# Decode keys turned by VectorE from pages gathered in the dense stage, in place of turns on TensorE

**Profile.** How to read it: one execution, slowest core, us unless ns; L and a number is a source line. 1 busy time by engine, 2 the same in 40 slices (tenths; PEclk the granted TensorE clock), 3 DMA queues, 4 the chain that set the end, 5 groups by cost and what they waited for, 6 DMA issues and landing times.

```text
span 1393.7 us, 19523 instructions
## 1 busy us (share of the span) xinstructions
PE 1345.1 (97%) x6994; PEld 1115.1 (80%) x6994; DVE 956.1 (69%) x923; ACT 797.3 (57%) x789; POOL 100.9 (7%) x128
## 2 busy tenths in 40 slices
PE   8799999989999999979999999999999999999995
PEld 6799999978767777568888888888888888888884
DVE  6534343455365444257888988888888888898886
ACT  4423232334555333136777777777777777777773
POOL 3100000002200000120001001010010010100101
PEclk9899999999999999969999999999999999999998
DMA  9543444221221321578999999999999999999991
GB/s 289 190 161 119 152 125 145 79 104 50 55 51 66 111 72 43 201 270 318 376 362 368 401 377 374 384 368 400 376 368 406 369 373 393 371 389 378 367 336 38
DMA packets 137302, 354.59 MB, mean 254 GB/s; under 512 B 18411, under 2 KB 54843, under 8 KB 137251
## 3 DMA queue, kind: packets, MB, share of 16 engines
q1 hardware_dynamic: 133643, 341.92, 66.9%
q0 software_dynamic: 3616, 12.09, 3.0%
HBM read 344.93 MB, written 9.20 MB: 254 GB/s over the span
## 4 chain that ended last, share of the span: by engine, by line
PE 92%; DVE 4%; ACT 2%; issue 1%; POOL 1%; DMA 0%; DVEq 0%; POOLq 0%; ACTq 0%
PE PS L1607 25%; PE PS L1608 25%; PE PS L1609 25%; PE PS L1923 3%; PE PS L1992 2%; PE PS L2061 1%; PE PS L1832 1%; PE PS L1899 1%; PE PS L2015 1%; PE PS L1600 1%; ACT SCR L747 1%; PE PS L1808 1%; PE PS L1878 1%; PE PS L1889 1%; PE PS L1781 1%
## 5 line engine op out<-in xcount | busy, mean ns | idle before, releaser
L1089 DVE TENSOR_TENSOR LOW<-RAW,UH 128x2048 fp32r<-128x2048 f32 x275 | 627.9, 2291 | 141.7 <-ACT UH L739 141.7
L739 ACT CAST UH<-RAW 128x2048 fp32r<-128x2048 f32 x275 | 526.3, 1915 | 247.1 <-PE PS L1609 247.1
L1607 PE MATMUL PS<-UH,XH 128*128 128x512 f32 (+1 forms) x768 | 288.7, 376 | 1.4 <-DVE XL L1485 1.4
L1608 PE MATMUL PS<-LOW,XH 128*128 128x512 f32 (+1 forms) x768 | 286.9, 374 | 0.0
L1609 PE MATMUL PS<-UH,XL 128*128 128x512 f32 (+1 forms) x768 | 286.1, 373 | 0.0
L1607 PEld LDWEIGHTS PS<-UH,XH 128*128 128x128 f32 x768 | 145.1, 189 | 27.4 <-DVE XL L1485 1.8
L1609 PEld LDWEIGHTS PS<-UH,XL 128*128 128x128 f32 x768 | 144.9, 189 | 25.9
L1608 PEld LDWEIGHTS PS<-LOW,XH 128*128 128x128 f32 x768 | 145.2, 189 | 24.6
L1607 PE MATMUL PS<-UH,ATH 128*128 128x512 f32 x352 | 137.9, 392 | 1.9 <-DVE ATL L1501 1.9
L1609 PE MATMUL PS<-UH,ATL 128*128 128x512 f32 x352 | 137.2, 390 | 0.0
L1608 PE MATMUL PS<-LOW,ATH 128*128 128x512 f32 x352 | 137.0, 389 | 0.0
(11 more groups left out here) (325 smaller groups left out, 1687.9 us busy)
## 6 DMA issues: line engine op xcount, KB each, us to landing
RAW<-in_moe_w_down SPq DMA_DIRECT2D x88, 1024.0 KB, 6.1
RAW<-in_moe_w_gate SPq DMA_DIRECT2D x64, 1024.0 KB, 5.5
RAW<-in_moe_w_up SPq DMA_DIRECT2D x64, 1024.0 KB, 5.6
RAW<-in_moe_w_gate SPq DMA_DIRECT2D x24, 768.0 KB, 7.7
RAW<-in_moe_w_up SPq DMA_DIRECT2D x24, 768.0 KB, 8.1
PAIR<-in_ffn_w_gate SPq DMA_DIRECT2D x11, 1024.0 KB, 5.5
PAIR<-in_ffn_w_up SPq DMA_DIRECT2D x11, 1024.0 KB, 8.5
RAW<-in_ffn_w_down SPq DMA_DIRECT2D x11, 1024.0 KB, 5.0
```

What stands on the lines that cost most here:

```text
L739: nc.scalar.copy(dst, src).then_inc(unit_high, 1)
L1089: V_.tensor_tensor(dst, src, high.bitcast(F32), ALU.subtract).then_inc(unit_low, 1)
L1607: mm(out, wh, xh, start=start, stop=False, skip_group_check=True)
L1608: mm(out, wh, xl, start=False, stop=False, skip_group_check=True)
```

**Timings so far.**

| what | value |
|---|---|
| time, median of 3 runs | 1396.58 us (1394.58 to 1397.29) |
| profiled execution, its own time | 1395.32 us |
| its span in the profile | 1393.7 us |
| PE busy | 1345.1 us (97%) |
| DVE busy | 956.1 us (69%) |
| ACT busy | 797.3 us (57%) |
| DMA | 354.59 MB, mean 254 GB/s |
| packets under 512 B | 18411 |
| chain that ended last | PE 92%; DVE 4%; ACT 2% |

**Computes.**

```python
x += MLA(rmsnorm(x))                       # after a pooling mixer and a dense SwiGLU
def mla_attend(q_nope, q_pe, q_pos, k_pos, ckv, kpe, w_uk, w_uv):
    q_lat = jnp.einsum('bqhn,chn->bqhc', q_nope, w_uk)
    s = jnp.einsum('bqhc,btc->bhqt', q_lat, ckv) + jnp.einsum('bqhr,btr->bhqt', q_pe, kpe)
    s = s.astype(jnp.float32) * ATTN_SCALE
    mask = k_pos[None, :] <= q_pos[:, None]
    s = jnp.where(mask[None, None], s, -1e30)
    p = jax.nn.softmax(s, axis=-1).astype(ckv.dtype)
    o_lat = jnp.einsum('bhqt,btc->bqhc', p, ckv)
    return jnp.einsum('bqhc,chv->bqhv', o_lat, w_uv)
...
past_ckv = cache_ckv[j][page_table].reshape(DB, -1, KV_LORA).astype(ckv_s.dtype)
past_kpe = cache_kpe[j][page_table].reshape(DB, -1, QK_ROPE).astype(kpe_s.dtype)
ckv_all = jnp.concatenate([past_ckv, ckv_s], axis=1)
kpe_all = jnp.concatenate([past_kpe, kpe_s], axis=1)
ms = mla_attention(qn_s, qp_s, pos_s, ckv_all, kpe_all, mla_w_uk[j], mla_w_uv[j], mla_w_o[j])
```

**Modification.**

- In the dense stage, after each of the weight loads of steps 3 to 10, SyncE gathers one sequence's eight pages from DRAM to DRAM: the latents as rows (CKD), the latents by quarters of 64 channels with blocks of 32 positions (LCD, in pieces of 256 bytes), and the rotary keys (KPD, in pieces of 128 bytes).
- Later the sequences' latents and rotary keys are loaded in that order into LC and LR (two tiles for sequences 1 to 7, one for sequence 0), four and six transfers each, and the rows in one transfer into CC, now two buffers.
- VectorE turns LC and LR in place, in blocks of 32 by 32. Channels c and c + 1 of a pair fall into two halves, so the even channels are one half and the odd the other; the projections' layouts follow that (KVN, WUK, WUV, OL).
- ScalarE's high parts (keys_high) and VectorE's low parts (keys_low) read the turned tiles: two of 1,024 columns and one rotary of two times 512 a sequence. No turns of keys and no copies of the rotary keys by GpSimd are left.
- Sequence 0 is turned and split among the queries; its scores are placed near the end of the prompt's loop. Scores alternate between two sets of PSUM banks, and the scores of b + 1 stand ahead of the turned probabilities of b (those of 1 behind the values of 0).
- At the end, TensorE adds tile 0 of the tokens to the sum through the identity, and ScalarE and VectorE read that sum in PSUM; routing waits for its two halves apart.

```diff
+    CKD = nc.dram_tensor("latents_gathered", (NB * PAST, KL), F32, kind="Internal").ap()
+    LCD = nc.dram_tensor("latents_by_quarter", (NB, BLK, 4, NG, CQ), F32, kind="Internal").ap()
+    KPD = nc.dram_tensor("rotary_gathered", (NB, BLK, NG, ROPE), F32, kind="Internal").ap()
...
+        def gather_pages(b):
+            with sp.Fori(0, NPG) as i:
+                page = sp.value_load(PAGES[0:1, b * NPG:(b + 1) * NPG][:, bass.ds(i, 1)], min_val=0, max_val=nphys - 1)
+                sp.dma_start(CKD[b * PAST:(b + 1) * PAST, :].rearrange("(n a r) c -> n a (r c)", n=NPG, a=16)[bass.ds(i, 1)]
+                             .rearrange("e a x -> (e a) x"),
+                             a["cache_ckv"][0].rearrange("n (a r) c -> n a (r c)", a=16)[bass.ds(page, 1)]
+                             .rearrange("e a x -> (e a) x")).then_inc(pages_gathered, 16)
+                sp.dma_start(LCD[b].rearrange("i q (n g) c -> n g (i q) c", n=NPG)[bass.ds(i, 1)].rearrange("e g x c -> (e g) x c"),
+                             a["cache_ckv"][0].rearrange("n (g i) (q c) -> n g (i q) c", i=BLK, q=4)[bass.ds(page, 1)]
+                             .rearrange("e g x c -> (e g) x c")).then_inc(pages_gathered, 16)
+                sp.dma_start(KPD[b].rearrange("i (n g) r -> i n g r", n=NPG)[:, bass.ds(i, 1)].rearrange("i e g r -> i (e g) r"),
+                             a["cache_kpe"][0].rearrange("n (g i) r -> n i g r", i=BLK)[bass.ds(page, 1)]
+                             .rearrange("e i g r -> (e i) g r")).then_inc(pages_gathered, 16)
...
         for c in range(RING_D, NC):
             load_dense(sp, c, c % RING_D)
+            gather_pages(c - RING_D)
...
-        def load_cache(b):
-            with sp.Fori(0, NPG) as i:
-                page = sp.value_load(PAGES[0:1, b * NPG:(b + 1) * NPG][:, bass.ds(i, 1)], min_val=0, max_val=nphys - 1)
-                one, to = bass.ds(page, 1), bass.ds(i, 1)
-                sp.dma_start(CC[b % 3][:, to, 0:KL], a["cache_ckv"][0, one, :, :].rearrange("e p c -> p e c"))\
-                  .then_inc(cache_in[b % 3], 16)
-                sp.dma_start(CC[b % 3][:, to, KL:KL + ROPE], a["cache_kpe"][0, one, :, :].rearrange("e p c -> p e c"))\
-                  .then_inc(cache_in[b % 3], 16)
...
+        def load_rows(b):
+            sp.dma_start(CC[b % 2][:, :, :], CKD[b * PAST:(b + 1) * PAST, :].rearrange("(n p) c -> p n c", p=P))\
+              .then_inc(cache_in[b % 2], 16)
+        def load_latents(b):
+            i = keys_tile(b)
+            for q in range(4):
+                sp.dma_start(LC[i][q * BLK:(q + 1) * BLK, :, :], LCD[b, :, q]).then_inc(keys_in[i], 16)
+        def load_rotary(b):
+            i = keys_tile(b)
+            for h in range(2):
+                for q in range(3):
+                    sp.dma_start(LR[i][h][q * BLK:(q + 1) * BLK, :, :], KPD[b, :, h * NG // 2:(h + 1) * NG // 2]).then_inc(keys_in[i], 16)
...
+        sp.wait_ge(pages_gathered, 16 * 3 * NPG * NB)
         sp.wait_ge(q_mm, 3 * NT)
-        for b in range(2):
-            load_cache(b)
+        load_latents(0)
+        load_rotary(0)
+        load_rows(0)
         sp.wait_ge(ql_mm, 2 * 2)
-        load_cache(2)
+        load_latents(1)
+        load_latents(2)
         for b in range(NB):
             sp.dma_start(KNEW[:, b, :], KVN[b * NS:(b + 1) * NS, 0, 0:KL]).then_inc(knew_in, 16)
+        sp.wait_ge(d_cte_dve, 3)
+        load_rows(1)
+        sp.wait_ge(v_ev, 6)
+        sp.wait_ge(ql_ev, 7)
+        sp.wait_ge(knew_in, 16 * NB)
+        sp.wait_ge(stored, 16 * (3 + 2 * NT))
+        load_rotary(1)
+        load_rotary(2)
         sp.wait_ge(s_oc, H // 2)
         sp.wait_ge(ql_ev, 5)
-        sp.dma_start(WO[:, :, :], a["mla_w_o"][0].rearrange("(k p) n -> p k n", p=P)).then_inc(wo_in, 16)
-        for b in range(3, NB):
-            sp.wait_ge(d_o, b - 2)
-            load_cache(b)
+        sp.dma_start(WO[:, :, :], a["mla_w_o"][0].rearrange("(k p) n -> p k n", p=P)).then_inc(wukvo_in, 16)
+        for b in range(2, NB):
+            if b + 1 < NB:
+                sp.wait_ge(d_cte_dve, 3 * b)
+                load_latents(b + 1)
+                load_rotary(b + 1)
+            sp.wait_ge(d_o, b - 1)
+            load_rows(b)
...
-        for b in range(NB):
-            pool.wait_ge(kpe_copied, H + b)
-            pool.wait_ge(cache_in[b % 3], 16 * 2 * NPG * (b // 3 + 1))
-            nc.gpsimd.tensor_copy(CC[b % 3][:, :, KL + ROPE:KC].rearrange("p n (i r) -> p n i r", i=2),
-                                  CC[b % 3][:, :, KL:KL + ROPE].unsqueeze(2).to_broadcast([P, NPG, 2, ROPE])).then_inc(kpe_copied, 1)
...
-        def cache_out(b, g):
-            act.wait_ge(d_ct, 6 * b + g + 1)
-            rows = P if g < 4 else 3 * ROPE
+        def keys_high(b, c):
+            act.wait_ge(keys_turned, 2 * b + (1 if b and c == 2 else 2))
+            if b >= 2:
+                act.wait_ge(d_s, b - 1)
+            if c < 2:
+                nc.scalar.copy(CTH[b % 2][:, c, :].rearrange("p (g i) -> p g i", i=BLK),
+                               LC[keys_tile(b)][:, :, c:CQ:2]).then_inc(d_cte_act, 1)
+            else:
+                for h in range(2):
+                    ins = nc.scalar.copy(CTR[b % 2][:, h * 512:(h + 1) * 512], LR[keys_tile(b)][h][:, :, :].rearrange("r g i -> r (g i)"))
+                ins.then_inc(d_cte_act, 1)
...
+        keys_high(0, 2)
         query_latents_high(2)
         act.wait_ge(lat_e, 9)
         nc.scalar.copy(NKH[:, :, :], CKT[:, :, 0:SMP]).then_inc(operand_high, 1)
+        keys_high(0, 0)
+        keys_high(0, 1)
         query_latents_high(3)
...
-        for b in range(NB):
-            if b + 1 < NB:
-                for g in range(3):
-                    cache_out(b + 1, g)
+        def probabilities(b):
             act.wait_ge(d_nm, b + 1)
-            nc.scalar.activation(PD[:, 0:PAST], PS[:, 0:2, :].rearrange("p b n -> p (b n)"), ACT.Exp, scale=SCALE,
+            if b:
+                act.wait_ge(d_pt, 3 * b)
+            first = score_bank(b, 0)
+            nc.scalar.activation(PD[:, 0:PAST], PS[:, first:first + 2, :].rearrange("p b n -> p (b n)"), ACT.Exp, scale=SCALE,
                                  bias=DS[:, 3:4], accum_out=DS[:, 4:5]).then_inc(d_exp, 1)
             nc.scalar.activation(PD[:, PAST:PAST + NS], DM[:, :], ACT.Exp, scale=SCALE,
                                  bias=DS[:, 3:4], accum_out=DS[:, 5:6]).then_inc(d_exp, 1)
-            if b + 1 < NB:
-                cache_out(b + 1, 3)
+        act.wait_ge(s_mm, NAU)
+        keys_high(1, 2)
+        probabilities(0)
+        for b in range(NB):
+            if b and b + 2 < NB:
+                for c in KEY_PARTS:
+                    keys_high(b + 2, c)
             act.wait_ge(d_pt, 3 * b + 1)
-            nc.scalar.copy(PDT[:, 0:4, :].rearrange("p a q -> p (a q)"), PS[:, turn_bank("probs", b, 0), :]).then_inc(d_ptc_act, 1)
-            if b + 1 < NB:
-                cache_out(b + 1, 4)
-                cache_out(b + 1, 5)
+            nc.scalar.copy(PDT[:, 0:4, :].rearrange("p a q -> p (a q)"), PS[:, score_bank(b, 0), :]).then_inc(d_ptc_act, 1)
             if b:
                 latent_out(b - 1)
+            else:
+                act.wait_ge(s_o, NAU)
+                for c in (0, 1):
+                    keys_high(1, c)
+                for c in KEY_PARTS:
+                    keys_high(2, c)
+            if b + 1 < NB:
+                probabilities(b + 1)
             if b >= NB - 2:
                 square(3, MIXED[b - NB + 2], x_mixed, 2 * (b - NB + 2) + 2, b - NB + 2, JUNK)
...
-        for t in range(NT):
-            square(4, t, x_added, t + 1)
+        act.wait_ge(back_mm, 1)
+        nc.scalar.activation(SCR[0:TT, :], summed_tile(), ACT.Square, scale=1 / 32, accum_out=SS[:, 12:13]).then_inc(squares, 1)
+        for t in range(1, NT):
+            square(4, t, x_added, t)
...
+        def turn_latents(b):
+            i = keys_tile(b)
+            dve.wait_ge(keys_in[i], 16 * 10 * ((b + 1) // 2) if b else 16 * 10)
+            blocks = LC[i][:, :, :].rearrange("p g (j c) -> p g c j", c=2)
+            V_.transpose(blocks, blocks).then_inc(keys_turned, 1)
+        def turn_rotary(b):
+            i = keys_tile(b)
+            dve.wait_ge(keys_in[i], 16 * 10 * ((b + 1) // 2) if b else 16 * 10)
+            for h in range(2):
+                flat = LR[i][h][:, :, :].rearrange("r g i -> r (g i)")
+                ins = V_.transpose(flat, flat)
+            ins.then_inc(keys_turned, 1)
+        turn_latents(0)
...
+        def keys_low(b, c):
+            dve.wait_ge(d_cte_act, 3 * b + KEY_PARTS.index(c) + 1)
+            if c < 2:
+                split = (slice(None), c, slice(None))
+                V_.tensor_tensor(CTL[b % 2][split].rearrange("p (g i) -> p g i", i=BLK), LC[keys_tile(b)][:, :, c:CQ:2],
+                                 CTH[b % 2][split].rearrange("p (g i) -> p g i", i=BLK).bitcast(F32),
+                                 ALU.subtract).then_inc(d_cte_dve, 1)
```

(230 more changed lines are left out.)

59 lines of the change are left out of this document (21 added, 38 removed).

**Outcome.** Change in run time: +8.5%.

The changed kernel takes 1515.15 us (1512.89 to 1522.62) where the kernel before took 1396.93 us on the same chip: a ratio of 1.0853 (95% interval 1.0809 to 1.0897), 118 us slower. Its profiled execution took 1512.89 us, with a span of 1511.0 us.

What follows compares the result with a forecast made beforehand. The prediction took TensorE to set the decode loop's pace, a 16.19 us period; its terms, -23.2 + 3 + 6 - 2 - 0.8 = -17 us, gave 1380 us, range 1368 to 1398 us.

Steps and rivals of the forecast that it cites:

- the strongest way to slower: Dense stage: the gather delays dense weights in the same queue, making about 1430 us; slower had a chance of 0.17.
- 24 us a sequence: Dense stage, gather's issue on the queue: three transfers a page take about 3 us, eight pages 24 us.
- perhaps 40 us: Dense stage: the gather's issue time for a sequence if its pieces are only 256 bytes.
- 2.02 us a page: Gather's basis: a page of two transfers took the queue 2.02 us to issue, so three take about 3 us.
- experts and end: At the end, one addition of 1.16 us leaves the path, of which 0.8 us remains as gain.
- 2.90 us of turns a sequence: Decode loop: turning the next keys leaves TensorE, 0.95 + 0.87 + 1.08 us per sequence, 23.2 us for eight.
- 3 and 6 us of waits: Decode loop: 3 us waiting for ScalarE's copies over six sequences, and about 6 us of idle TensorE at the start.
- The turns' removal: Decode loop: taking the key turns off TensorE and giving them to VectorE saves 23.2 us over eight sequences.
- the 0.5 us a pass of waiting for ScalarE: Decode loop: ScalarE's copy of turned probabilities ends 4.0 us after the scores, TensorE wants it at 3.5; six sequences, 3 us.
- The first sequence's move: The first sequence moves from the decode loop into the prompt stage, worth 2 us.
- The start: Decode loop's start: second and third sequences' low parts wait behind turns and a maximum, about 6 us of idle TensorE.

**Why the prediction was wrong.**

The forecast was 1380 us, faster by 17 us; the change is slower by 118 us, a ratio of 1.0853 (1.0809 to 1.0897).

**The main cause is the gather on SyncE in the dense stage.** It makes SyncE's serial chain of instructions longer than TensorE's work: a dense step took TensorE 23.0 us before, and SyncE's step with eight pages is 41.8 us. The weights of the next steps, and at last WIN, the attention's first weight, are issued behind the gather, WIN 148.5 us later than before. The dense stage ends 128.2 us later, and everything behind it is 10.9 us shorter. Added alone to the kernel before, the gather made 1526.7 us, 128 us more; with one sequence gathered instead of eight, the changed kernel took 1385.0 us.

**The step of the prediction that failed** is that it gave the gather no term in the sum and named it only as the strongest way to slower, at 1430 us with a chance of 0.17. It had the parts: 24 us a sequence by the rate of the transfers into SBUF, "perhaps 40 us" with small pieces. The 40 came near (37.8 us, and 41.8 with the step's own weights), but no row was given for it, so that is in part luck. What was missing was the other side of the comparison, TensorE's step of 23.0 us, which SyncE's own weight issues in the timeline give directly. With it, even the cheap estimate of 24 us exceeds the step, and the shortfall repeats: 8 x (41.8 - 23.0) = 150 us. Some 20 us of that are slack (from the issue of WIN to the last products of the dense stage it was 40.0 us before and is 19.7 after), which leaves about the 128 us measured; which buffers give the slack was not separated. No working stood behind the price of 1430 us; the prediction's own 40 us, added up over eight steps and less that slack, would have made some 1510.

**Why the step is so long.** Three transfers a page were taken at the pace that two into SBUF had, 2.02 us a page; measured were 4.1 us, and 9.0 for the first page behind the weights. Large pieces in place of small ones cut the step to 28.7 us and the time to 1416.5 us; leaving out the look-up in the page table, which moves no data, cut it to 36.6 us and 1467.6 us. So both SyncE's own instructions and what small pieces add to them stand on the path. The long issue of the first page ended, in seven steps, within 0.6 us of the landing of that step's weights, and with the look-up left out it lasted longer (6.1 to 6.8 us) and ended with the landing again, within 1.0 us. That points to a queue that pushes back; no run tests it. Whether the other, slightly longer issues are the making of the pieces is open. The Trainium skill, page "Perfetto Trace Analysis", section "What "DMA-bound" means", says that an issuing engine whose track is solid with transfers is itself the limit and that larger descriptors help. The runs agree in part: large pieces won 99 us, with the transfer engines 44% busy. But SyncE's track was not solid: the three issues fill about 2.3 of the 4.1 us of a page, and the look-up's 47.5 us shows that the instructions between them count too. The same page, section "DMA Optimizations", says that spreading transfers over the engines that can issue them may help where the making of descriptors is the limit; here the whole gather from idle GpSimd's queue took 1384.9 us, 0.9913 (0.9883 to 0.9943) of before, and 1388.3 us when it was repeated.

**The later stages were right in kind and off in size:** 10.9 us gained in the traces instead of 17. The terms:

| term | forecast | measured |
|---|---|---|
| first sequence, in the prompt's stage | -4.9 | -1.4 |
| from the first values to the second | +3.1 | +9.5 |
| six further passes | -14.4 | -17.7 |
| last values to the copied output | 0 | +2.6 |
| routing | 0 | -2.4 |
| experts and end | -0.8 | -1.5 |

(The forecast's 2.90 us of turns a sequence and its 3 and 6 us of waits are shared out over the terms; a pass was 16.2 us and is 13.3.) The turns' removal was judged well (2.90 us a pass forecast); the 0.5 us a pass of waiting for ScalarE does not show in the net, 2.96 us. The first sequence's move was over-priced. The start was under-priced: TensorE stood still for 3.8 and 5.7 us, and after each the granted clock was 0.65 and 0.60, so that the first values (probabilities times latents) took 5.96 us instead of 3.69. With TensorE kept busy by turns of the identity in the first of the waits, and the gather on GpSimd, the clock stayed at 1.00 and the first values took 3.69 us, against 5.08 without that fill. Reordering didn't free the start: the wait moved to the fourth sequence's load, and then to the output projection's 4 MB. With the gather on GpSimd and the start filled and reordered, the kernel took 1379.98 us, 0.9862 (0.9831 to 0.9893). That this is the time forecast for the change as it stands does not bear the forecast out: it is another kernel.

**What to carry to other kernels.**

Work that is moved into an idle stretch needs a budget there: compare the issuing engine's step, with look-ups and loop included, with the step of the engine that sets the pace, and multiply the excess by the number of steps; an excess of a few us hides in the slack, as half the gather did, and what goes beyond the slack is paid. Here the queue that carried the weights just in time was a bad place for 192 more transfers, and an issuing engine that nothing waited for was a good one.

**What the runs showed of the hardware that was not expected.**

- A transfer from DRAM to DRAM with addresses from a register took SyncE 0.52 to 0.58 us to issue in 16 pieces, 0.73 us in 512 pieces of 256 bytes and 0.98 us in 128 pieces of 128 bytes (medians). In seven of eight dense steps the first of the last kind, soon behind the weights, took 4.7 to 5.8 us, to within 0.6 us of their landing; with large pieces the longest of the two re-cut kinds was 1.4 us.
- GpSimd's queue took the same small pieces while 83% of the transfer engines' time was in use (200 to 240 us), and the dense weights still came in time: TensorE was busy throughout.
- TensorE's granted clock was 1.00 (2.4 GHz) in the 3.8 us in which it had nothing to do and, between its two levels, 0.58 in the 2.7 us after; with the wait filled with turns, in the kernel with GpSimd's gather, it stayed at 1.00.
